# Contiguous quarters for the first loads, and two score banks ahead of the output banks after an attention group

### What is the reference?

```python
xn = rmsnorm(x, norm_mix_g[l])
u = xn @ w_in[l]                                   # (B,S,5120): b, c, v | q, k, v | gates
y_a = short_gated_conv(b_g, c_g, v_a, conv_w[l]) @ w_a_out[l]
a = p[:, :, 0] - lam * p[:, :, 1]                  # p: two softmax maps with ALiBi bias
o = rmsnorm(einsum(a, v), subln_g[l]) * (1.0 - lam_init)
y_b = o.reshape(Bsz, S, DIFF_WIDTH) @ w_b_out[l]
x = x + (g_a * y_a + g_b * y_b) @ w_o[l]
h = rmsnorm(x, norm_mlp_g[l]) @ w_mlp_in[l]
x = x + jnp.square(jax.nn.relu(h)) @ w_mlp_out[l]
return rmsnorm(x, norm_final_g)
```

### Which lines change?

Three things are changed. The weights Wk and Wv, and the transposed inputs of blocks 0 and 4, lie in DRAM as four quarters, each contiguous (128 x 1024 float32), where before a quarter was 4 KB out of each 16 KB row; the last quarter of block 4 is one transfer and no longer two. Of the eight folds of Wv, two and no longer four stand ahead of the copies of the key banks. And after an attention group `oring` begins with the score banks 0 and 1, before it goes round banks 4 to 7 (with bank 7 first when no work is held over).

```diff
--- before.py
+++ after.py
@@ -260,8 +260,9 @@
     xs_d = din("xs", [SEQ, D])
     xh_d = din("xh", [32, D])
     xhT_d = din("xhT", [128, 256])
-    wk_d = din("wk", [128, 4096])
-    wv_d = din("wv", [128, 4096])
+    wk_d = din("wk", [4, 128, 1024])
+    wv_d = din("wv", [4, 128, 1024])
+    xf_d = din("xf", [2, 4, 128, 1024])
     wq_d = din("wq", [128, 4096])
     wc_d = din("wc", [128, 12288])
     wg_d = din("wg", [128, 16384])
@@ -1117,15 +1118,12 @@
     ld(gm.ap, cst_d[:, C_GMIX:C_GMIX + 8], [gm])
     slot_of[0], slot_of[4] = 1, 0
     for q in range(4):
-        cload(span(Wk[2 * q:2 * q + 2]), wk_d[:, 1024 * q:1024 * q + 1024], Wk[2 * q:2 * q + 2] + ["wk%d" % q])
-        wload(XT[1], xT_d[0], 2 * q, 2, 512)
-        if q < 3:
-            wload(XT[0], xT_d[4], 2 * q, 2, 512)
-    for c in (6, 7):
-        wload(XT[0], xT_d[4], c, 1, 512)
+        cload(span(Wk[2 * q:2 * q + 2]), wk_d[q], Wk[2 * q:2 * q + 2] + ["wk%d" % q])
+        cload(span(XT[1][2 * q:2 * q + 2]), xf_d[0, q], XT[1][2 * q:2 * q + 2])
+        cload(span(XT[0][2 * q:2 * q + 2]), xf_d[1, q], XT[0][2 * q:2 * q + 2])
     ld(cbf.ap, cbf_d, [cbf], ["wk3"])
     for q in range(4):
-        cload(span(Wv[2 * q:2 * q + 2]), wv_d[:, 1024 * q:1024 * q + 1024], Wv[2 * q:2 * q + 2] + ["wv%d" % q])
+        cload(span(Wv[2 * q:2 * q + 2]), wv_d[q], Wv[2 * q:2 * q + 2] + ["wv%d" % q])
     ld(cst.ap, cst_d, [cst], ["wv3"])
     for q in range(2):
         cload(span(Wq[4 * q:4 * q + 4]), wq_d[:, 2048 * q:2048 * q + 2048], Wq[4 * q:4 * q + 4] + ["wq%d" % q])
@@ -1146,7 +1144,7 @@
                     mm(bs[h][0], Wk[c].ap[:, h * 128:(h + 1) * 128], x[c].ap, c == 0, c == 7, [Wk[c], x[c]], [bs[h][1]])
         square(0, q, "act")
         square(4, q, "dve")
-    for c in range(4):
+    for c in range(2):
         fold_gain(Wv, c)
     for h in range(4):
         act(lambda e, h=h: e.copy(KT[0][h].ap, b0[h][0]), [b0[h][1]], [KT[0][h]])
@@ -1162,7 +1160,7 @@
                 mm(v[t][0], x[c].ap[:, t * 128:(t + 1) * 128], Wv[c].ap, c == 0, c == 7, [Wv[c], x[c]], [v[t][1]])
 
     v0 = [obank() for t in range(4)]
-    for c in range(4, 8):
+    for c in range(2, 8):
         fold_gain(Wv, c)
     v_part(x0, v0, 0)
     square_sums(0)
@@ -1412,7 +1410,7 @@
                     if g == 3 and 0 < p["h"] < 3:
                         bg(0.0, lambda h=p["h"]: w1_load(h), wait=3)
             idle()
-        oring[0] = Ring([4, 5, 6, 7] if work else [7, 4, 5, 6])
+        oring[0] = Ring(([] if work else [7]) + [0, 1] + [4, 5, 6, 7] * 40)
         if g < 3:
             until(marks[g + 1])
             limits[g + 1] = max(limits[g + 1], pos[0])
@@ -1491,6 +1489,7 @@
         return w.reshape(w.shape[0] // 128, 128, w.shape[1]).transpose(1, 0, 2)
 
     flat = lambda a: np.ascontiguousarray(a).reshape(128, -1)
+    quarters = lambda a: np.ascontiguousarray(a.reshape(128, 4, 1024).transpose(1, 0, 2))
     w = rows(inputs["w_in"][0])
     wc = np.stack([np.concatenate([w[:, :, 512 + 128 * c:640 + 128 * c], w[:, :, 1024 + 128 * c:1152 + 128 * c],
                                    w[:, :, 128 * c:128 + 128 * c]], axis=2) for c in range(4)], axis=1)
@@ -1500,7 +1499,7 @@
     col = lambda a, n: f(a).reshape(n, 128).T
     lam = np.concatenate([f(inputs[k][0]) for k in ("lambda_q1", "lambda_k1", "lambda_q2", "lambda_k2")])
     common = {
-        "wk": flat(w[:, :, 2048:2560]), "wv": flat(w[:, :, 2560:3072]), "wq": flat(w[:, :, 1536:2048]),
+        "wk": quarters(flat(w[:, :, 2048:2560])), "wv": quarters(flat(w[:, :, 2560:3072])), "wq": flat(w[:, :, 1536:2048]),
         "wc": flat(wc), "wg": flat(wg), "wa": flat(rows(inputs["w_a_out"][0])),
         "wb": flat(rows(inputs["w_b_out"][0])), "wo": flat(rows(inputs["w_o"][0])), "w1": flat(w1),
         "w2": flat(rows(inputs["w_mlp_out"][0])), "gfin": f(inputs["norm_final_g"]).reshape(1, D),
@@ -1522,6 +1521,7 @@
         m = dict(common)
         m["xs"] = xs
         m["xT"] = np.ascontiguousarray(xs.reshape(8, 512, 8, 128).transpose(0, 3, 2, 1)).reshape(8, 128, 4096)
+        m["xf"] = np.stack([quarters(m["xT"][0]), quarters(m["xT"][4])])
         m["xh"] = xh
         m["xhT"] = np.ascontiguousarray(xh.reshape(32, 8, 128).transpose(2, 1, 0)).reshape(128, 256)
         m["cst"] = np.ascontiguousarray(np.concatenate([
```

### What does the profiler show before the change?

How to read it: one execution, slowest core, us unless ns; L and a number is a source line. 1 busy time by engine, 2 the same in 40 slices (tenths; PEclk the granted TensorE clock), 3 DMA queues, 4 the chain that set the end, 5 groups by cost and what they waited for, 6 DMA issues and landing times.

```text
span 1167.6 us, 20164 instructions; the slowest of 8 cores (1164.2 to 1167.6 us)
## 1 busy us (share of the span) xinstructions
PE 1124.9 (96%) x7106; PEld 559.4 (48%) x7106; DVE 463.1 (40%) x1039; ACT 539.3 (46%) x722; POOL 76.1 (7%) x109
## 2 busy tenths in 40 slices
PE   5989999999999999999999999999999999999997
PEld 1445455545555555555544444444444444444444
DVE  1368665654555532434454535212221222122212
ACT  1376588587766788888422223311231033003301
POOL 4102010100010000000100001000000000000000
PEclk9899999999999999999999999999999999999999
DMA  9985542362092086276399348951210140012011
GB/s 109 190 201 88 144 121 76 80 131 47 15 193 51 25 143 139 31 192 131 45 248 200 133 110 162 169 132 54 67 60 1 54 118 9 20 53 73 1 37 55
DMA packets 73922, 114.07 MB, mean 98 GB/s; under 512 B 36544, under 2 KB 39104, under 8 KB 72800
## 3 DMA queue, kind: packets, MB, share of 16 engines
q0 software_dynamic: 20624, 39.92, 23.0%
q1 hardware_dynamic: 53056, 72.60, 21.0%
q10 hardware_dynamic: 144, 0.26, 0.1%
HBM read 117.03 MB, written 29.36 MB: 125 GB/s over the span
## 4 chain that ended last, share of the span: by engine, by line
PE 91%; ACT 2%; DMA 2%; DVE 2%; issue 2%; POOL 1%; DVEq 0%; ACTq 0%; POOLq 0%
PE ps_all L450 91%; DMA big<-wv 2%; ACT big L819 2%; POOL big L454 1%; ACT big L942 0%; DVE big L953 0%; DVE big L956 0%; DVE big L738 0%; DVE big L870 0%; DVE big L763 0%; DVE big L664 0%; DVE big L887 0%; DVE big L674 0%; DVE big L730 0%; DVE big L828 0%
## 5 line engine op out<-in xcount | busy, mean ns | idle before, releaser
L450 PE MATMUL ps_all<-big 128*128 128x512 bf16 (+7 forms) x7106 | 1124.9, 324 | 36.0 <-DMA big<-xT 15.2
L450 PEld LDWEIGHTS ps_all<-big 128*128 128x128 bf16 (+1 forms) x7106 | 559.4, 98 | 601.2 <-issue 116.4
L819 ACT ACTIVATE big<-ps_all,big 128x1024 bf16<-128x1024 f32 (+3 forms) x384 | 340.0, 926 | 102.5 <-PE ps_all L450 92.0
L1054 ACT ACTIVATE big<-ps_all 128x512 bf16<-128x512 f32 x128 | 76.3, 597 | 139.5 <-PE ps_all L450 139.3
L1055 DVE TENSOR_TENSOR big<-big 128x512 bf16<-128x512 bf16 x128 | 54.5, 426 | 155.8 <-ACT big L1054 155.4
L1071 ACT ACTIVATE big<-big 128x1024 bf16<-128x1024 f32 x15 | 15.8, 1056 | 195.6 <-DVE big L1066 195.6
L953 DVE SCALAR_TENSOR_TENSOR big<-big,ps_all 128x512 f32<-128x512 f32 x64 | 44.0, 688 | 128.9 <-PE ps_all L450 128.7
L1066 DVE SCALAR_TENSOR_TENSOR big<-ps_all,big 128x512 f32<-128x512 f32 x30 | 22.5, 751 | 153.6 <-PE ps_all L450 153.6
L942 ACT ACTIVATE big<-ps_all,big 128x512 f32<-128x512 f32 x64 | 43.8, 686 | 79.1 <-PE ps_all L450 76.9
L900 POOL TENSOR_TENSOR big<-big 128x4 f32<-128x4 f32 x16 | 17.0, 1063 | 283.4 <-DVE big L898 187.3
L1073 POOL TENSOR_TENSOR big<-big 128x1 f32<-128x1 f32 x15 | 8.2, 545 | 400.3 <-DVE big L1072 400.3
(11 more groups left out here) (79 smaller groups left out, 293.5 us busy)
## 6 DMA issues: line engine op xcount, KB each, us to landing
big<-xs SPq DMA_DIRECT2D x40, 512.0 KB, 6.8
big<-w POOLq DMA_DIRECT2D x11, 1024.0 KB, 14.2
xm_sp<-big SPq DMA_DIRECT2D x16, 512.0 KB, 7.1
big<-xm_sp SPq DMA_DIRECT2D x16, 512.0 KB, 5.7
out<-big SPq DMA_DIRECT2D x15, 512.0 KB, 2.6
big<-xT POOLq DMA_DIRECT2D x12, 512.0 KB, 12.4
xn_sp<-big SPq DMA_DIRECT2D x4, 1024.0 KB, 4.6
big<-xn_sp SPq DMA_DIRECT2D x4, 1024.0 KB, 9.4
```

What stands on the lines that cost most here:

```text
L450: S.op("pe", lambda e: e.matmul(out, lhsT, rhs, start=start, stop=stop, skip_group_check=skip), reads, writes, cost, k)
L819: act(lambda e, a=a, b=b, c=c, s=s, PT=PT, scale=scale: e.activation(PT.ap[:, :, a:b], Sb[s][:, :, a:b], AF.Exp, bias=ccol(C_BTAB + c), sc ...
L1054: act(lambda e: e.activation(r.ap, ps, AF.Relu), [key], [r])
```

### How fast was the old version?

| | us |
|---|---|
| median of 3 runs | 1168.95 (1168.24 to 1170.65) |
| profiled execution, its own time | 1169.11 |
| its span on the slowest core (core 4) | 1167.6 |
| spans of the eight cores | 1164.2 to 1167.6 |
| TensorE busy in the span | 1124.9 (96%) |
| TensorE idle before matmuls | 36.0, of which 15.2 until a transfer of xT |
| VectorE, ScalarE busy | 463.1, 539.3 |

### Did it help?

The edit saved 0.61% of the run time.

The changed kernel takes 1161.52 us (median), the kernel before 1168.98 us beside it: the ratio is 0.9939, with a 95% interval from 0.9927 to 0.9951, so it is 0.6% or 7.1 us faster.

A forecast was written before the change was run, and what follows sets the result against it. TensorE, busy for 96% of the span, was taken as the bound, with waits for transfers at the start. Gains of 2 + 0.7 + 0.9 = 3.6 us from 1168.95 gave about 1165.4 us, within 1160.8 to 1169.3.

The forecast's parts named there:

- the first term: At the start, contiguous quarters raise the transfer rate of the first 30 us by a tenth: 2 us, between nothing and 4.
- The two orders: Key-bank copies moved ahead of a waiting fold, 0.7 us, and other banks in place of the output banks, 0.9 us.
- The fold order: Two key-bank copies go ahead of a fold waiting 1.59 us for wv; TensorE waits 1.2 us for them: 0.7 us.
- The bank order: Banks whose readers are long done replace the output banks, saving a 1.2 us evacuation wait and perhaps others: 0.9 us.
- The way to be slower: Quarters bring nothing; first scores wait for score banks, fillers worse, 0.7 us at three groups and more: 1171.8 us; slower 0.07.

### Why was the prediction right in direction and short in size?

The forecast was 1165.4 us, 3.6 us faster, within 1160.8 to 1169.3 us; the kernel takes 1161.5 us, 7.1 us faster by the ratio of 0.9939. The direction and the place were right. The step that was off is the size of the first term, the gain from faster first transfers: 2 us were counted, 4 at most, and the quarters alone gave 6.8. That the time still lies in the range is in part luck: with the first term at its largest (4 + 0.7 + 0.9 = 5.6 us) the sum reaches 1163.35 us, and only the width of the range beyond that holds the measured time.

**The main cause.** The first weights and inputs (Wk, Wv and the transposed inputs of two blocks, 4 MB once converted to bf16) were read in pieces of 4 KB whose rows lie 16 KB apart, and that pitch slowed them. With the rows moved to 20 KB apart and not one other edit, the kernel takes 1162.2 us, 6.9 us less than before, as much as nearly the whole change. The DMA engines stay full either way (share 1.04 and 1.08), but from 15 to 30 us they move 166 GB/s instead of 124 on the slowest core, and 162 to 166 instead of 121 to 154 over all eight. Padding also moves the tensors' places in DRAM, which no run changed alone.

**The first transfers, mis-sized.** The prediction saw that full engines moved only 124 GB/s where they later moved 163, asked whether the pitch was the reason, and then took a tenth more rate as its case, for 2 us (0 to 4). On the slowest core the rate rose by a third (124 to 168), to what the trace of the kernel before already showed for the next window; on the middle core it rose by a quarter (136.5 to 168). The quarters alone, without the other two parts, gave 6.8 us. What was also left out is the clock: in the 15 us windows in which TensorE waited between quarters, the granted clock of the slowest core had means of 0.89 and 0.77 of full speed, that is, it was at the 1.2 GHz level for part of each. At 9.75 and 12.19 us of busy time that cost an estimated 0.11 x 9.75 + 0.23 x 12.19 = 3.9 us; the same sum gives 1.1 to 3.0 us on the seven other cores. In the changed kernel its slowest core had the full clock in both windows, and two of the eight cores lost an estimated 1.6 us. Together this accounts for the lead at the start, between the slowest core before and the slowest after: the waits for inputs fell from 15.2 to 9.5 us, 2.2 us of waits for VectorE went, the clock gave back an estimated 3.9, in all 11.8 us, and the first broadcast of row scales came 11.7 us sooner. On the middle core it came 8.85 us sooner.

The prediction also said that the pieces stay at 4 KB. That is so but for the last quarter of block 4, which came as two transfers of 2 KB pieces; joined into one, with nothing else changed, it gave no gain that can be measured (ratio 0.9995).

**Contiguity is not what helps.** Quarters laid out contiguously gave no more than quarters 20 KB apart (1161.5 against 1162.6 us; the intervals of their ratios overlap widely). It is the distance of 16 KB that hurts. In the Trainium skill, "DMA: Bandwidth & Descriptors", section "Latency and other measured facts", there is a row on power-of-two row pitches: rates fall at 2 MiB and more, 512 KiB still gives 207 GB/s where the full rate is 214, 4 KiB of padding on a 4 MiB pitch restores it, and the cause (rows that fall on the same memory channel in step) is given as an inference. The trace agrees with the remedy: 4 KB of padding raised 124 to 166 GB/s. The row gives no pitch below 512 KiB, and its copies are of another kind (16 KiB pieces, other queues); going by it alone 16 KB would not be suspected, yet here, with 4 KB pieces on eight cores at once, it was slow. The measurement decides for this kernel.

**The two orders, 0.7 and 0.9 us: there on the middle core, hardly in the time.** The prediction took each as gained on the core that sets the time. The spans of the cores tell them apart (us, median over the executions of each kernel):

| kernel | middle core | slowest core |
|---|---|---|
| before | 1165.3 | 1167.1 |
| with the two new orders alone | 1163.8 | 1167.2 |
| with the quarters alone | 1159.8 | 1160.5 |
| with the quarters and the new fold order | 1160.3 | 1161.7 |
| changed, all three | 1157.6 | 1159.9 |

Together the orders are worth 1.5 us on the middle core with the old loads and 2.2 with the new, near the 1.6 that was forecast. In the time of the kernel they are worth nothing with the old loads (ratio 0.9999, 0.9987 to 1.001), where the slowest core is one whose first transfers came late, and 0.4 to 0.6 us with the new (ratios 0.9942 and 0.9939, intervals that overlap).

**The fold order, 0.7 us: given back.** Copying the key banks before the fold that waits for the second quarter of wv does take away TensorE's wait for the copies, and with the quarters in place it brings the first broadcast 2.0 us forward. But the convolution product at the end of the first group does not come sooner (124.35 and 124.75 us): ScalarE's waits for xs grow from 1.3 to 2.4 us on the mean core, and with the quarters and this order alone the kernel took 1163.45 us, 1.3 us more than with the quarters alone.

**The bank order, 0.9 us: right in its mechanism, larger than forecast.** The 1.2 us wait for the evacuation of an output bank was met at the end of the first group and, on most cores, nowhere else; with the old order put back in the changed kernel it returned as 1.18 us, the time rose by 1.9 us (1.5 by the ratios, whose intervals overlap), and the convolution product came 3.0 us later on the middle core. What the order is worth beside the old fold order was not measured.

**A price that was not foreseen.** The gain at the start is larger than the gain at the end: between the slowest core before and the slowest after, the lead is 11.7 us at the first broadcast and 8.2 us behind the first attention group, because the work had run ahead of later transfers. TensorE waited 2.83 us for exponentials that stood behind ScalarE's wait for a tile of xs, and 1.01 us for wc. The sooner a core was, the more it waited: ScalarE waited 3.3 and 3.1 us for xs on two of the three cores whose first broadcast came near 44 us, and 0.2 us or nothing on the two at 47. The experiment that left out the xs tiles of block 1 was expected to give this back, and hardly did: without them those waits on ScalarE went, and the middle core ended 0.7 us sooner (1156.9 against 1157.6), but the time shows no gain (ratio 0.9938 against 0.9939, an interval 5 us wide), since a core whose first transfers came late then sets it.

**The way to be slower** that the prediction named (first scores waiting for score banks, at three groups) did not show: behind 124 us the lead of the changed kernel stays close to 8 us to the end.

What stays open: with the 16 KB pitch in DRAM tensors of their own the kernel took 1165.9 us, 3.1 us less than before, and three of eight cores moved data fast. With the old loads, the last quarter as one transfer gave nothing in the time, and neither did the two orders together, so where these 3.1 us come from is not shown. Which cores are slow may hang on where the tensors lie, but that was not tried, and what happens inside the memory is shown by no run here.

### What carries over to other kernels?

When DMA engines are full and yet move clearly less than in a neighbouring stretch, count the neighbour's rate as one of the cases, and try the distance between rows in DRAM: 4 KB of padding is a small edit, and it gave here 6.9 of 7.1 us. Count the clock with the waits: around the gaps between transfers it was at its lower level for a part of the time, at an estimated 1.1 to 3.9 us for each core. And follow one marker instruction through all cores from start to end: it shows where a gain is made, where it is given back, and whether the core that loses it is the one that counts. A gain on the middle core is not yet a gain in the time.

### What did the runs show of the hardware?

- Transfers of 128 pieces of 4 KB (float32 converted to bf16) by eight cores at once, from 15 to 30 us, DMA engines full: rows 16 KB apart gave 121 to 154 GB/s on each core (124 on the slowest), rows 20 KB apart 162 to 167 in two kernels, contiguous pieces 165 to 169 in the changed kernel.
- At the same pitch of 16 KB, in other DRAM tensors, one core moved 127 GB/s from 15 to 30 us and another 180: the harm depends on more than the pitch.
- On the slowest core before, TensorE's granted clock had means of 0.89 and 0.77 in two windows of 15 us in which it waited repeatedly for quarters. In the changed kernel it was 1.00 from 15 to 30 us on all eight cores and 0.89 on two of them from 30 to 45 us; with the pitch alone changed, 0.89 there on six.
